# Scan stage: convolution taps read the projected rows in PSUM, the bank is held until the last tap

## What was changed

ScalarE writes only the centre tap; the padded copy and GpSimd's zeroing of its borders are gone. VectorE's side taps read the bank, each only on the positions that its shift leaves inside the 256. TensorE, before it overwrites a bank, waits for the last tap of the column that was in it (`cv_acc`), where it waited for the copy (`pr_copy`). VectorE's order is new too: the six columns are done two per slot, in slots 2, 4 and 6, the first of a pair at the slot's start (ahead of the scan's state operations) and the second ahead of the slot's lo piece. The arena keeps its layout.

```diff
@@ -365,7 +365,7 @@
         btok = [v3(s0.take(512), 4), v3(sx.take(512), 4)]
         xtok = [v3(s0.take(4 * 512), 4) for _ in range(2)]
         cbm = [a.take(512).rearrange("p (d b n) -> p d b n", d=2, b=2) for a in (s0, sx)]
-        cpad = [s0.take(2 * 260).rearrange("p (s n) -> p s n", s=2) for _ in range(2)]
+        s0.take(2 * 2 * 260)
         cacc = [s0.take(512) for _ in range(2)]
         xE = [s0.take(512), sx.take(512)]
         s0.take(512)
@@ -933,9 +933,6 @@
                 pool.tensor_copy(hi[:, p, :], raw[:, slot(u), (p % 2) * PIECE:(p % 2 + 1) * PIECE]).then_inc(first_hi, 1)
             for r in range(SPL):
                 hi_grp(r)
-            pool.wait_ge(xsplit_done, norms(N_SSM + 4))
-            for t in cpad:
-                pool.memset(t, 0.0).then_inc(zeroed, 1)
             for r in range(SPL, 8 + SPL):
                 hi_grp(r)
             for g in range(N_GROUPS):
@@ -1359,7 +1356,11 @@
                     pe.wait_ge(xmod_done, norms(12))
                 for c in range(2):
                     if h == 0 and n > 0:
-                        pe.wait_ge(pr_copy, 2 * n - 1 + c)
+                        before, g_, i_ = ssd_order[n - 1]
+                        if before == "z":
+                            pe.wait_ge(pr_copy, 2 * n - 1 + c)
+                        else:
+                            pe.wait_ge(cv_acc, 6 * g_ + (2 * i_ if before == "x" else CONV_B) + c + 1)
                     w = 512 if kind == "x" or (kind == "bc" and c == 0) else SEQ
                     o = bank[c][:, 0:w]
                     for t in range(4):
@@ -1512,7 +1513,7 @@
 
             def late_fill(g, n):
 
-                pe.wait_ge(*((pr_copy, 12) if g == 0 else (gn_copy, N_GROUPS - 1)))
+                pe.wait_ge(*((cv_acc, 12) if g == 0 else (gn_copy, N_GROUPS - 1)))
                 fill(bank[0][:, 0:256] if g == 0 else bank[5][:, 256:512], n)
 
             def scan(g, k):
@@ -2247,17 +2248,15 @@
                 else:
                     act.wait_ge(piece_used, 2 * (S_GRP + u) + 2)
                 if n == 0:
-                    act.wait_ge(zeroed, 4)
+                    act.wait_ge(xsplit_done, norms(N_SSM + 4))
                 if n >= 2:
-                    act.wait_ge(cv_acc, n - 1)
                     act.wait_ge(cv_out, n - 1)
                 ns = 1 if i == CONV_C else 2
                 ch = (4 * g, 4 * g + 1, 4 * g + 2, 4 * g + 3, 16 + g, 20 + g)[i]
                 a = V_CONVW + (D_CONV // 2) * 24 + ch
                 src = bank[i % 2][:, 0:ns * SEQ]
                 A_(cacc[n % 2][:, 0:ns * SEQ], src, ACT.Identity, scale=cols[:, a:a + 1],
-                   bias=cols[:, V_CONVB + ch:V_CONVB + ch + 1])
-                A_(cpad[n % 2][:, 0:ns, 2:2 + SEQ], v3(src, ns), ACT.Copy).then_inc(pr_copy, 1)
+                   bias=cols[:, V_CONVB + ch:V_CONVB + ch + 1]).then_inc(pr_copy, 1)
 
             def conv_out(g, i):
                 n = 6 * g + i
@@ -3043,18 +3042,15 @@
                 ch = (4 * g, 4 * g + 1, 4 * g + 2, 4 * g + 3, 16 + g, 20 + g)[i]
                 ns = 1 if i == CONV_C else 2
                 dve.wait_ge(pr_copy, 2 * conv_unit(g, i) + i % 2 + 1)
-                o = v3(cacc[n % 2][:, 0:ns * SEQ], ns)
-
-                def tap(t):
-                    a = V_CONVW + t * 24 + ch
-                    return cpad[n % 2][:, 0:ns, t:t + SEQ], cols[:, a:a + 1]
-
+                o, x = (v3(t[:, 0:ns * SEQ], ns) for t in (cacc[n % 2], bank[i % 2]))
                 side = [t for t in range(D_CONV) if t != D_CONV // 2]
                 for j, t in enumerate(side):
                     if j > 0:
                         dve.wait_ge(cv_v, 3 * n + j)
-                    x, w = tap(t)
-                    STT(o, x, w, o, ALU.mult, ALU.add).then_inc(cv_v if t < D_CONV - 1 else cv_acc, 1)
+                    a, by = V_CONVW + t * 24 + ch, t - D_CONV // 2
+                    to = o[:, :, max(0, -by):SEQ - max(0, by)]
+                    STT(to, x[:, :, max(0, by):SEQ - max(0, -by)], cols[:, a:a + 1], to, ALU.mult, ALU.add
+                        ).then_inc(cv_v if t < D_CONV - 1 else cv_acc, 1)
 
             def norm_ab(g):
 
@@ -3070,6 +3066,8 @@
                    ALU.subtract).then_inc(gf_done, 1)
 
             def project(g, k):
+                if g < N_GROUPS and k in (2, 4, 6):
+                    conv(g, k - 1)
                 lo_to(used_by(g - 1, k) + SPL - 1)
                 if g == N_GROUPS:
                     if k in (1, 2):
@@ -3077,8 +3075,6 @@
                     if k in (5, 6):
                         norm_lo(k - 5)
                     return
-                if 2 <= k <= 7:
-                    conv(g, k - 2)
                 if k == 9:
                     dve.wait_ge(cb_t, g + 1)
                     for d in range(2):
@@ -3136,6 +3132,8 @@
             def scan(g, k):
                 if k == 0 and g > 0:
                     gated(g - 1)
+                if g + 1 < N_GROUPS and k in (2, 4, 6):
+                    conv(g + 1, k - 2)
                 if k in (2, 4):
                     state(g, k // 2 - 1)
                 project(g + 1, k)
@@ -3148,6 +3146,8 @@
                     seg(g, k)
 
             for k in range(SLOTS):
+                if k in (2, 4, 6):
+                    conv(0, k - 2)
                 project(0, k)
                 if k == 7:
                     dve.wait_ge(dt_t, 1)
```

## What the kernel has to compute

```python
def _dwconv(u, w, bias):            # D_CONV = 5 taps over time, one weight per channel and tap
    out = lax.conv_general_dilated(u, w[:, None, :], window_strides=(1,),
                                   padding=[(CONV_PAD, CONV_PAD)], ...)   # CONV_PAD = 2, zeros outside
    return out + bias
...
    rest = h @ w_in[:, D_INNER:]
    xbc = jax.nn.silu(_dwconv(rest[..., :CONV_DIM], conv_w, conv_b))      # x, B and C of the scan
    xs, bm, cm = ...                                                      # 4 groups
    y_f, s_f = _ssd_scan(xs, dt[:, :, 0], A[0], bm, cm, h0_f, with_out)
    y_b, s_b = _ssd_scan(flip(xs), flip(dt[:, :, 1]), A[1], flip(bm), flip(cm), h0_b, with_out)
```

## The kernel as it stood

| quantity | value |
|---|---|
| time, median of 3 runs | 1865.52 us (1864.11 to 1866.02) |
| the profiled execution | 1866.04 us, span 1864.1 us, granted clock 0.993 |
| TensorE matmul busy | 1799.0 us (97%) |
| VectorE busy | 1144.9 us (61%) |
| ScalarE busy | 893.3 us (48%) |
| GpSimd busy | 138.3 us (7%) |
| scan, 800 to 850 us | TensorE 46.91 us, VectorE 43.05 us, ScalarE 29.20 us, GpSimd 29.57 us |
| scan, 850 to 900 us | TensorE 46.91 us, VectorE 45.05 us, ScalarE 30.62 us, GpSimd 22.61 us |

### Profiler output for the unedited kernel

One profiled execution on the slowest core, in us unless ns is written; L12 is line 12 of the kernel. 1 busy time (PEld: TensorE's weight loads), 2 busy tenths in 40 slices (PEclk: granted clock), 3 DMA queues, 4 the chain that ended last, 5 costly groups with the idle time before them and its releaser, 6 DMA issues.

```text
span 1864.1 us, 25616 instructions
## 1 busy us (share of the span) xinstructions
PE 1799.0 (97%) x10135; PEld 1319.2 (71%) x10136; DVE 1144.9 (61%) x1453; ACT 893.3 (48%) x1410; POOL 138.3 (7%) x107
## 2 busy tenths in 40 slices
PE   6989999999999999899999999999999999999997
PEld 5976788888888877677788566665666666655563
DVE  3266476765657787698867665555555565545544
ACT  3335573222246645465666455455454454444433
POOL 1000000000000124444510000000000000000000
PEclk9999999999999999999999999999999999999999
DMA  9456215656355532022249999999999999999995
GB/s 355 145 204 250 91 46 181 209 197 202 137 196 188 164 93 68 26 89 68 91 163 375 368 390 405 409 412 413 412 405 412 412 413 410 408 412 412 412 407 240
DMA packets 182457, 498.21 MB, mean 267 GB/s; under 512 B 10347, under 2 KB 62907, under 8 KB 167995
## 3 DMA queue, kind: packets, MB, share of 16 engines
q1 hardware_dynamic: 181760, 495.93, 70.5%
q10 hardware_dynamic: 571, 0.57, 0.1%
HBM read 495.42 MB, written 1.05 MB: 266 GB/s over the span
## 4 chain that ended last, share of the span: by engine, by line
PE 75%; DVE 9%; DMA 5%; SPq 4%; ACT 3%; issue 2%; POOL 1%; ACTq 0%; DVEq 0%; POOLq 0%
PE bank L1003 12%; PE bank L1004 11%; PE bank L1005 11%; PE bank L1693 9%; PE bank L1685 4%; PE bank L1268 4%; PE bank L1270 4%; PE bank L1269 4%; DMA raw<-in_moe_gu_w_dram 3%; DVE ar L3057 3%; SPq L853 2%; SPq L848 1%; DVE lo L2678 1%; PE bank L1368 1%; PE bank L1369 1%
## 5 line engine op out<-in xcount | busy, mean ns | idle before, releaser
L2697 DVE TENSOR_TENSOR lo<-raw,hi 128x1024 fp32r<-128x1024 f32 x182 | 216.3, 1221 | 171.4 <-ACT hi L1987 169.8
L2678 DVE TENSOR_TENSOR lo<-raw,hi 128x1024 fp32r<-128x1024 f32 x172 | 213.5, 1247 | 145.8 <-ACT hi L1967 142.4
L1967 ACT ACTIVATE hi<-raw 128x1024 fp32r<-128x1024 f32 x130 | 137.2, 1061 | 260.1 <-PE bank L1270 172.7
L1987 ACT ACTIVATE hi<-raw 128x1024 fp32r<-128x1024 f32 x182 | 186.4, 1056 | 149.2 <-DMA raw<-in_moe_gu_w_dram 56.2
L1003 PE MATMUL bank<-hi,xg_t 128*128 128x512 f32 x448 | 182.5, 407 | 2.8 <-DVE lo L2697 1.2
L1004 PE MATMUL bank<-lo,xg_t 128*128 128x512 f32 x448 | 175.2, 391 | 0.0
L1005 PE MATMUL bank<-hi,xg_t 128*128 128x512 f32 x448 | 174.9, 390 | 0.0
L2697 DVE TENSOR_TENSOR lo<-ar,hi 128x1024 fp32r<-128x1024 f32 x94 | 112.0, 1222 | 93.1 <-ACT hi L1987 92.0
L1003 PE MATMUL bank<-hi,hth 128*128 128x512 f32 x400 | 160.0, 400 | 2.6 <-DVE lo L2697 2.6
L1004 PE MATMUL bank<-lo,hth 128*128 128x512 f32 x400 | 156.0, 390 | 0.0
L1005 PE MATMUL bank<-hi,htl 128*128 128x512 f32 x400 | 155.8, 390 | 0.0
(11 more groups left out here) (400 smaller groups left out, 3436.0 us busy)
## 6 DMA issues: line engine op xcount, KB each, us to landing
raw<-in_moe_gu_w_dram SPq DMA_DIRECT2D x126, 1024.0 KB, 16.7
raw<-in_moe_down_w_dram SPq DMA_DIRECT2D x60, 1024.0 KB, 16.9
ar<-in_moe_gu_w_dram SPq DMA_DIRECT2D x59, 1024.0 KB, 18.4
out_slot<-in_moe_gu_w_dram SPq DMA_DIRECT2D x39, 1024.0 KB, 16.4
ar<-in_moe_down_w_dram SPq DMA_DIRECT2D x33, 1024.0 KB, 16.1
raw<-in_ada_w_dram SPq DMA_DIRECT2D x14, 2048.0 KB, 8.8
raw<-in_ffn_gu_w_dram SPq DMA_DIRECT2D x22, 1024.0 KB, 5.2
raw<-in_ffn_down_w_dram SPq DMA_DIRECT2D x22, 1024.0 KB, 4.9
```

Source lines behind the costliest of these rows:

```text
L1967: A_(hi[:, p % SPL, :], raw[:, slot(u), (p % 2) * PIECE:(p % 2 + 1) * PIECE], ACT.Copy).then_inc(hi_ready, 1)
L1987: A_(hi[:, q % SPL, :], m_raw(i)[:, (q % 2) * PIECE:(q % 2 + 1) * PIECE], ACT.Copy).then_inc(m_hi, 1)
L2678: TT(lo[:, p % SPL, :], raw[:, u, h * PIECE:(h + 1) * PIECE], hi[:, p % SPL, :].bitcast(F32), ALU.subtract).then_inc(done, 1)
L2697: TT(lo[:, q % SPL, :], src[:, (q % 2) * PIECE:(q % 2 + 1) * PIECE], hi[:, q % SPL, :].bitcast(F32), ALU.subtract).then_inc(m_lo, 1)
```

## A guess before measuring

The prediction took VectorE and TensorE as almost equally loaded in the scan stage; 17.5 us of new waits against some 8 us removed gave about +9 us, passed on whole: 1874 us, range 1860 to 1886.

## On the chip

Change in run time: +1.3%.

The changed kernel takes 1889.15 us (median of 4 runs, 1888.86 to 1891.85) against 1865.16 us before: 24.0 us more, ratio 1.0132, interval 1.0115 to 1.0150 (the median before is of 4 runs too, one more than above). Forecast were 1874 us, with a range from 1860 to 1886 us. The direction is right, the size is not.

What follows compares the result with a forecast made beforehand.

Steps and rivals of the forecast that it cites:

- Cheaper taps that buy nothing: Scan stage, VectorE: 512-column taps fall from 1054 ns to about 0.7 us, some 30 us saved, at most about 10 gained.
- The wait in slot 4: TensorE waits for column 2's taps an estimated 2.3 us, then 1.6 us for the second bank; 12 us over three groups.
- In slot 6 the wait: TensorE's bank wait of about 3.7 us replaces one of about 2.4 us in two groups, +2.5 us.
- The sum of the new waits: TensorE in scan stage and first group: 17.5 us lost, against some 8 us of removed waits, about +9 us.
- The removed waits: TensorE no longer waits some 8 us: 3 us for ScalarE's copies, 5 us for VectorE and GpSimd.
- the copies' waits: TensorE shows 4.0 us of waits for ScalarE's copies; 3 us of them counted among the removed waits.
- The first group: VectorE's first taps begin at 670.2 us, TensorE wants the bank near 667 us: 5 us wait, some 3 us remain.
- The other side: Relieved VectorE runs well ahead, most bank waits vanish, near 1858 us; faster by over 0.2% given 0.22.

## Looking back

### Why the forecast had the direction and missed the size

In the scan stage the next group's projections run beside the scan of a group, in ten slots. TensorE sums their columns in two PSUM banks in turn, and VectorE adds four side taps to each column, in pairs of columns in slots 2, 4 and 6. Three of the four scans have such projections beside them; the first group is projected ahead of the first scan.

**The main cause is the held bank together with where the taps stand in VectorE's order.** The new order alone, with the padded copy and without the hold, took 1871.35 us (1866.06 us for the kernel before beside it). With the hold added, and nothing else, it took 1913.35 us, 42.0 us more. The changed kernel, which has order and hold and reads its taps from PSUM, took 1889.15 us. With the bank still held, but the first column of a pair put ahead of the segment operation, in which VectorE waits for TensorE, the three scans took 208.3 us instead of 221.7 us; with the state sums behind the pair as well, 201.3 us (203.3 us before). The hold is dear in slots 4 and 6 because the taps there stand behind an operation for which VectorE itself waits for TensorE. No run holds the bank under the old order of one column per slot, so what the new order adds to the price of the hold is not shown.

**Cheaper taps that buy nothing: right.** The forecast said that taps shrink to about 0.7 us, some 30 us of VectorE's time, and that at most 10 us of it could count. Taps over 512 columns went from 1054 to 746 ns, VectorE became 28.5 us less busy, and its segment operation waited 45.6 us in sum for TensorE instead of 8.1 us. The price of a tap does show under the hold: with the bank held and taps from SBUF (882 ns, and a copy ahead of them) the kernel took 1913.35 us, 24.2 us more. The Trainium skill ("SBUF — State Buffer", "Who interferes with whom") says that a VectorE instruction with two SBUF inputs contends with a GpSimd instruction that reads SBUF, and one with at most one SBUF input, outside VectorE's two-port modes, does not. The trace agrees: in the kernel before the 96 taps from SBUF took 752 ns at the median and up to 1789 ns; with the bank held and taps from SBUF, four in a row took 3.11 us beside an idle GpSimd and 4.48 or 4.79 us beside a busy one; those from PSUM took 746 ns on average. So the saving is mainly GpSimd's interference taken away, and not a faster source.

**The wait in slot 4: the right mechanism and nearly the right size.** Forecast were 2.3 us for the first bank and 1.6 us for the second. Measured were 2.67 us for the first; the second was covered by 12 matmuls at half clock, and showed as 1.72 us once useless matmuls had kept the clock up. In slot 6 the wait was 3.53 us (forecast 3.7), and it replaced 1.40 and 0.60 us, not 2.4.

**The sum of the new waits: the step that failed.** The forecast added 22.4 us of new waits (12 in slot 4, 7.4 in slot 6, 3 in the first group), took 4.8 us off in slot 6 for waits that they replace and 8 us for waits that vanish, and came to about 9 us. Measured from the first mark of the stage to the last, TensorE idled 30.1 us for taps, and the same 1926 matmuls took 8.7 us longer, 313.9 instead of 305.2 us: 38.8 us against 22.4. The removed waits do not explain the miss: TensorE's other idle time fell from 17.1 to 3.4 us, 13.7 us where the forecast took off 12.8. That it comes so close is partly luck, since the forecast counted the copies' waits twice (in slot 6 and again in the 8 us), while waits for ScalarE that it did not name shrank too. The sum of 30.1, less 13.7, plus 8.7 gives the 25.1 us by which the stage grew. What the forecast had too small or left out follows.

**The first group: mis-sized by half.** A wait of 5 us was forecast, of which 3 us would remain; it was 5.46 us, and the stage grew by 6.5 us (41.1 to 47.6 us). With the new order alone it stayed at 41.3 us, and with the hold added it took 49.5 us, so there the hold is the cause. The forecast assumed that later work would absorb a part of the wait. In fact another wait followed (1.37 us at the next bank), and VectorE, idle 6.09 us ahead of the next pair, could catch nothing up.

**Waits that the forecast left out.** In slot 2 the second column stands behind the state sum, and TensorE waits 2.10 us for it in the first scan and 0.9 us in each of the next two. With the state sums moved behind the pair the three scans became 7.1 us shorter, at 5.1 us more in the last scan. In slot 7 of the first scan TensorE waits 3.9 us ahead of a few matmuls of no use that now wait for the last tap; a wait of 3.24 us close behind them shrank to 1.69 us.

**The clock: a term put at nothing.** Behind the 5.46 us wait the granted clock was 0.50 for 4 us, and behind the waits in slots 4 the 512-column matmuls started every 0.43 instead of 0.23 us; some 34 matmuls of the stage started so, 0.2 us late each, an estimated 6.7 of the 8.7 us. What that is worth depends on the wait. With the waits left in place and filled with useless matmuls, the kernel took 1886.81 us, 2.3 us less by the medians and 4.2 us by the stages of the profiled executions, since TensorE then waited for the second bank instead. With the first taps of a pair put earlier, 6.9 of the 13.4 us that came back in the three scans were matmul time.

**The new order was not priced by itself.** It moved the segment operations of slots 3 and 4 from 8.4 to 11.5 us apart, and alone it cost 5.3 us in the three scans. There the waits end with the padded copy, which the changed kernel lacks, so how much of the 24.0 us is the order's own stays open.

**The other side** (a relieved VectorE runs ahead and the bank waits vanish, near 1858 us) did not come: VectorE can't run ahead of an operation that needs TensorE's latest result, and it waited 45.6 us for such results.

### What to carry to other kernels

Before a buffer's release is moved from an engine's copy to another engine's last use, look at what stands ahead of that use in the second engine's order: if it is an operation that waits for the engine that wants the buffer, the time between the two becomes a wait, however fast the use itself is. List every place where the buffer is wanted again, the second buffer of a pair and the start of the stage too, since here the places left out were as dear as some that were counted. Such a change often comes with a new order; price the order by itself, as a change of its own. If the hold is wanted, put the releasing operations into the idle time ahead of the blocking one: here that alone took 13.4 of 221.7 us out of three scans.

### What the runs showed of the hardware

- A slow clock behind a wait can hide the next wait. Behind a wait of 2.67 us TensorE's 512-column matmuls started every 0.43 instead of every 0.23 us, and giving it the full clock returned 2.3 us by the medians, because the second bank's 1.72 us came into view.
- One call of the 256-column fp32 filling matmul leaves two records, and takes 0.44 us (22 in 9.66 us), not the 0.22 us of a record.
- Taps from PSUM were steady at 744 to 748 ns with 508 or 510 columns, with GpSimd at work beside them; those from SBUF took 752 ns at the median and 1789 ns at most. Four in a row from SBUF took 3.11 us beside an idle GpSimd and 4.48 or 4.79 us beside one that was busy for more than half of the time.
